# A mixture-of-experts block on one core: gate-up weights in transfers of 4 MB, the ring as four quads

## The chip, the cores and the metric

The kernel runs on one core of one Trainium2 chip. The metric is the device time of one execution in microseconds (us), on that core.

## What is computed

One layer in float32 on 256 rows of 1024 values. The first third (dilated attention, a state-space mixer, gates and an output product) is `x = x + mixed @ w_out`. The second, which this change is about, is a mixture of 32 experts of which every row uses four:

```python
def _moe(h, w_router, b_router, w_gate_up, b_gate_up, w_down, b_down):
    logits = (xt @ w_router + b_router).astype(jnp.float32)
    top_vals, top_idx = lax.top_k(logits, TOP_K)
    gate_w = jax.nn.softmax(top_vals, axis=-1)
...
    def expert_block(args):
        xb, e = args
        gu = xb @ w_gate_up[e] + b_gate_up[e]
        gate, up = gu[:, :D_EXPERT], gu[:, D_EXPERT:]
        gate = jnp.minimum(gate, SWIGLU_LIMIT)
        up = jnp.clip(up, -SWIGLU_LIMIT, SWIGLU_LIMIT)
        act = gate * jax.nn.sigmoid(SWIGLU_ALPHA * gate) * (up + 1.0)
        return act @ w_down[e] + b_down[e]
```

`w_gate_up[e]` is 1024 x 2048 float32 (8.4 MB) and `w_down[e]` is 1024 x 1024 (4.2 MB). All 32 experts are read, 402.7 MB in all.

## The kernel before, in words

**The weights and the ring.** An expert's weights are cut into 12 units of 2048 float32 on each of 128 partitions (1.05 MB): units 0 to 7 are gate-up, 8 to 11 are down. They go through 16 slots of the same size, used in turn: slot `(q * UNITS + u) % SLOTS`. Slots 0 to 11 are the tensor `ring`; 12 and 13 are `late` and 14 and 15 the first half of `XT_flat`, both in the tensor `rest`. `moe_weights` (L340) issues one transfer for two units (2.1 MB), so that a partition gets two neighbouring rows of `w_gate_up` or four of `w_down`: in both cases one contiguous run of 16 KB. Each pair of slots has its semaphore (`pair_full`, L154).

**Who issues.** SP issues all of them, in order. `refill` (L466) waits until `unit_used` says that the two units which held these slots are used up; TensorE raises it. Ahead of the loop, expert 0's units come as slots fall free from the first part of the kernel: 6 and 7 with 8 and 9 at L432, 10 and 11 at L450, then 2 and 3, 4 and 5, 0 and 1 (L456). Slots 0 to 4 are the slots of the prologue's weights; 14 and 15 hold `x1T` and `mT` until the output product and the router's product are done (`xo_done`, `partial_done`), 12 and 13 are free before that.

**Who uses them.** For each expert TensorE runs `expert` (L1395). The selected rows are gathered ahead into `XeT`, transposed (`gather`, L1362), by products with one-hot matrices; since a partition holds rows 2p and 2p+1 of a block of 256, the gather takes every second column of `h2`. The gate-up product has two halves of the output (`ch` 0 and 1) for each unit `kt`, 16 steps of four matrix instructions each, at L1401, in the order that `GATE_UP` gives:

```python
            GATE_UP = [(0, kt) for kt in range(LEAD)]
            for kt in range(KT - LEAD):
                GATE_UP += [(0, kt + LEAD), (1, kt)]
            GATE_UP += [(1, kt) for kt in range(KT - LEAD, KT)]
```

With LEAD = 4 this is 0 to 3 for `ch` 0; then 4, 5, 6, 7 for `ch` 0, each followed by 0, 1, 2, 3 for `ch` 1; then 4 to 7 for `ch` 1. A unit is used up at its `ch` 1 step. A step of `ch` 0 waits for its unit. Then come two down products (L1417) of two units each, with transposes (L1408), gathers for the next experts (L1367) and, after every second expert, a scatter (L1374) around them. Below, even experts are those with the scatter (0, 2, ..., 30), odd ones those without.

Of the kernel before, what the change touches and what calls it, by code (L numbers as in the profile page):

```python
# [20 lines left out]
P = 128  # L21
SEQ = 256
TT = SEQ // P
D = 1024
KT = D // P
# [30 lines left out]
def build(nc, a, consts, out):  # L56
    ctx = ExitStack()
    with ctx:
        ring = ctx.enter_context(nc.sbuf_tensor("ring", [P, RING * SLOT], F32))
        rest = ctx.enter_context(nc.sbuf_tensor("rest", [P, 28600], F32))  # L60
        cursor = {"ring": PRO * SLOT, "rest": 0}

        def sem(name):
            return ctx.enter_context(nc.semaphore(name))
# [6 lines left out]
        def part(region, at, n):  # L71
            return region[:, at:at + n]
# [18 lines left out]
        XT_flat = take("rest", 4 * 2048)  # L91
# [59 lines left out]
            "negmax_ready ex_ready route_ready rank_done wt_done wt_copied counted passes_known rstd2 acc_done summed "  # L151
            "out_stored").split()}
        slot_full = [sem(f"slot_full{i}") for i in range(PRO)]
        pair_full = [sem(f"pair_full{i}") for i in range(SLOTS // 2)]  # L154
        M = {n: sem("moe_" + n) for n in (
            "onehots sel_ready gathered xT gw_ready swt scatter_w up_gate half_done gmin clipped sigm act_ready act_trans actT "
            "y_low y_high unit_used iota_ready").split()}
# [100 lines left out]

        cursor["moe"] = 0
        after_BT = KT * SEQ + 4 * 2048 + 16 * P  # L260
        late = rest[:, after_BT:after_BT + 2 * SLOT]
        moe_flat = rest[:, after_BT + 2 * SLOT:after_BT + 3072 + 3072 + TT * VW]
        MOE_ROOM = 3072 + 3072 + TT * VW - 2 * SLOT

        def moe(n):
            at = cursor["moe"]
            cursor["moe"] += n
            assert cursor["moe"] <= MOE_ROOM
            return moe_flat[:, at:at + n]
# [6 lines left out]
        tri = part(qkT_flat, 2728, P)  # L276
        pick4 = moe(48)
        pick = pick4[0:96, :]
        XeT = [part(XT_flat, 4096, 1024).rearrange("p (k r) -> p k r", k=KT), moe(1024).rearrange("p (k r) -> p k r", k=KT)]
        acT = part(XT_flat, 6400, 512).rearrange("p (k r) -> p k r", k=KT)  # L280
        ysb = part(XT_flat, 5120, 1024)
        SW = part(XT_flat, 6144, SEQ)
        gain2 = part(XT_flat, 7168, D)
        iota2 = moe(CAP)
        iota32 = moe(32)
        ones = part(qkT_flat, 2856, P)
# [30 lines left out]
        wgu = a["w_gate_up"][0]  # L317
        wdn = a["w_down"][0]

        def slot_at(s):  # L320

            if s < RING:
                return ring[:, SLOT * s:SLOT * (s + 2)]
            return late if s < RING + 2 else part(XT_flat, 0, 2 * SLOT)

        def slot(q, u):

            s = (q * UNITS + u) % SLOTS
            return part(slot_at(s - s % 2), SLOT * (s % 2), SLOT)

        def landed(q, u):

            return pair_full[(q * UNITS + u) % SLOTS // 2]

        def full(q, u, group):

            turn = (q * UNITS + u) // SLOTS
            return landed(q, u), (group * (GROUP * UNITS // SLOTS) + turn + 1) * 16

        def moe_weights(sp, e, q, u):  # L340

            if u < KT:
                src = wgu[bass.ds(e, 1), P * u:P * (u + 2), :].rearrange("o (p i) n -> p (o i n)", i=2)
            else:
                src = wdn[bass.ds(e, 1), 2 * P * (u - KT):2 * P * (u - KT + 2), :].rearrange("o (p i) n -> p (o i n)", i=4)
            sp.dma_start(slot_at((q * UNITS + u) % SLOTS), src).then_inc(landed(q, u), 16)

        def table(eng, d, link):

# [37 lines left out]
        def _(sp):  # L387
# [40 lines left out]
            for n in range(PRO, n_units):  # L428
                if n == U_OUT - 1:

                    sp.wait_ge(S["y_done"], 1)
                    for u in range(PRO + 1, PRO + 5, 2):  # L432
                        moe_weights(sp, 0, 0, u)
                load_unit(n)
                if n == U_OUT:
                    sp.wait_ge(S["proj_done"], n_job)
                    sp.dma_start(x1[:, :, :], x_rows).then_inc(S["x_back"], 16)

                    sp.wait_ge(S["y_done"], 1)
# [10 lines left out]
            moe_weights(sp, 0, 0, UNITS - 2)  # L450
            sp.wait_ge(S["mixed_ready"], 4)
            for r in range(3):
                sp.dma_start(bgu[32 * r:32 * r + 32, :], a["b_gate_up"][0]).then_inc(S["bias_in"], 16)

            sp.wait_ge(S["z_ready"], 1)
            for u in (2, 4, 0):  # L456
                for s in range(u, min(u + 2, PRO)):
                    sp.wait_ge(*freed[max(range(s, n_units, PRO))])
                moe_weights(sp, 0, 0, u)

            moe_weights(sp, 1, 1, 0)
            sp.wait_ge(S["xo_done"], 4)
            sp.wait_ge(S["partial_done"], 1)
            moe_weights(sp, 1, 1, 2)

            def refill(n, e, q, u):  # L466

                sp.wait_ge(M["unit_used"], n * UNITS + (u + 2 - SLOTS))
                moe_weights(sp, e, q, u)

            for q in range(1, GROUP):
                for u in range(SLOTS - UNITS if q == 1 else 0, UNITS, 2):
                    refill(q, q, q, u)
            with sp.Fori(1, GROUPS) as g:
                for q in range(GROUP):
                    for u in range(0, UNITS, 2):
                        refill(g * GROUP + q, g * GROUP + q, q, u)
            sp.wait_ge(S["passes_known"], 1)
            fullest = sp.value_load(cnt_int[0:1, 0:1], min_val=0, max_val=SEQ)
            with sp.Fori(1, PASSES) as p:  # L480
                with sp.If(fullest > p * CAP):
                    with sp.Fori(0, GROUPS) as g:
                        for q in range(GROUP):
                            for u in range(0, UNITS, 2):
                                refill(p * EXPERTS + g * GROUP + q, g * GROUP + q, q, u)
                    sp.nop()
                with sp.Else():
                    sp.nop()
                sp.nop()
# [630 lines left out]
        def _(pe):  # L1120
# [241 lines left out]
            def gather(bank, half, ks):  # L1362

                for k in ks:
                    kt = 4 * half + k
                    for t in range(TT):
                        ins = mm(bank[:, 2 * CAP * k:2 * CAP * (k + 1)], h2[:, t, 2 * P * (kt // 2) + kt % 2:2 * P * (kt // 2 + 1):2],  # L1367
                                 G[:, t, :, :].rearrange("p u r -> p (u r)"), start=t == 0, stop=t == TT - 1)
                return ins

# [189 lines left out]
```

## Time and profile before

| | |
|---|---|
| median of 3 runs | 1254.34 us (1254.29 to 1255.33) |
| profiled execution | 1252.98 us |
| its span | 1251.2 us |
| TensorE busy | 1158.2 us, 93% |
| mean granted TensorE clock | 0.977 |
| bytes moved | 444.34 MB, 355 GB/s over the span |
| gate-up transfers | 128 of 2048 KB, 25.5 us from issue to landing |
| down transfers | 64 of 2048 KB, 28.7 us |

Busy time of an engine says how long it had work, not whether somebody waited for it. The chain of waits is followed back from the last instruction, at each step to what released it; the windows give busy time, granted clock and DMA share of a stretch. The time outside the span is 1.8 us.

### The profile page before, as it was taken

The numbers are of one execution on the slowest core, as the hardware profiler recorded it, in microseconds if no ns is written. First come the engines' busy times: TensorE is split into PE (matmuls) and PEld (weight loads), VectorE is DVE, ScalarE is ACT, GpSimd is POOL, SyncE is SP. The second block draws the span as 40 slices with busy tenths as digits, with TensorE's granted clock in tenths as the row PEclk, the third lists the DMA queues.
The fourth block names the chain that finished last, engine by engine and source line by source line (L and its number), as shares of the span: only waits on it lengthen the run. The fifth ranks groups of instructions, "written<-read, shape, count | busy, mean of one in ns | idle before, by whom it ended". The sixth has DMA issues, their size and how long they took to land.

```text
span 1251.2 us, 14783 instructions
## 1 busy us (share of the span) xinstructions
PE 1158.2 (93%) x5808; PEld 541.1 (43%) x5808; DVE 425.5 (34%) x810; ACT 213.9 (17%) x392; POOL 77.7 (6%) x86
## 2 busy tenths in 40 slices
PE   5599888999999999999899999989899999998997
PEld 4255776774444344334333333333343334333333
DVE  7668763435322223222222222222222222222222
ACT  3413434222111111111111011101111111010110
POOL 2764100002000000000000000000000000000000
PEclk9799998999999999999999999999999999999999
DMA  9954211558799999999999999999999999999994
GB/s 284 195 182 137 99 68 68 190 193 306 307 428 427 427 429 428 428 429 427 427 427 430 429 427 429 428 428 428 428 428 430 429 428 428 428 428 428 428 429 186
DMA packets 48049, 444.34 MB, mean 355 GB/s; under 512 B 7952, under 2 KB 9872, under 8 KB 23088
## 3 DMA queue, kind: packets, MB, share of 16 engines
q1 hardware_dynamic: 48016, 443.88, 86.7%
q8 instruction: 23, 0.38, 0.1%
q14 instruction: 10, 0.08, 0.0%
HBM read 442.68 MB, written 1.18 MB: 355 GB/s over the span
## 4 chain that ended last, share of the span: by engine, by line
PE 54%; DMA 36%; DVE 4%; SPq 3%; ACT 1%; issue 1%; DVEq 0%
PE bank L1401 22%; DMA ring<-w_gate_up 22%; DMA rest<-w_gate_up 12%; PE bank L1417 9%; PE bank L1255 4%; PE bank L1367 3%; PE bank L1374 3%; PE bank L1224 2%; PE bank L1300 2%; PE bank L1408 1%; DMA ring<-w_in 1%; PE bank L1294 1%; DVE ring L817 1%; PE bank L1211 1%; PE bank L1271 1%; PE bank L1245 1%
## 5 line engine op out<-in xcount | busy, mean ns | idle before, releaser
L1401 PE MATMUL bank<-ring,rest 128*64 128x512 f32 x1536 | 356.6, 604 | 16.6 <-DMA ring<-w_gate_up 16.1
L1401 PEld LDWEIGHTS bank<-ring,rest 128*64 128x64 f32 x1536 | 109.8, 139 | 238.8 <-issue 196.2
L505 ACT ACTIVATE rest<-bank 128x256 f32<-128x256 f32 (+3 forms) x198 | 94.4, 492 | 563.1 <-PE bank L1408 331.0
L1417 PE MATMUL bank<-ring,rest 128*64 128x512 f32 x768 | 175.4, 598 | 0.0
L1401 PE MATMUL bank<-rest 128*64 128x512 f32 x512 | 126.5, 605 | 18.3 <-DMA rest<-w_gate_up 18.3
L1036 DVE COPY rest<-bank 64x512 f32<-64x512 f32 x32 | 21.9, 683 | 318.3 <-PE bank L1417 318.3
L1011 DVE TENSOR_SCALAR rest<-bank 64x512 f32<-64x512 f32 x64 | 43.7, 683 | 177.1 <-PE bank L1401 177.1
L657 ACT ACTIVATE rest<-rest 64x512 f32<-64x512 f32 x64 | 40.0, 625 | 364.8 <-DVE rest L1011 364.8
L1367 PE MATMUL bank<-rest 128*128 128x128 f32 x544 | 94.2, 303 | 1.3 <-DVE rest L1001 1.3
L1367 PEld LDWEIGHTS bank<-rest 128*128 128x128 f32 x544 | 72.6, 195 | 44.8 <-issue 40.5
L1417 PEld LDWEIGHTS bank<-ring,rest 128*64 128x64 f32 x768 | 50.8, 136 | 88.8 <-issue 85.0
L1224 PE MATMUL bank<-ring,rest 128*128 128x512 f32 (+1 forms) x160 | 66.7, 576 | 18.1 <-DMA ring<-w_in 18.1
L1401 PEld LDWEIGHTS bank<-rest 128*64 128x64 f32 x512 | 36.3, 139 | 93.1 <-issue 63.6
L1028 DVE CAST rest<-rest 96x64 bf16 x32 | 6.1, 191 | 188.5 <-PE bank L1401 188.5
L1374 PE MATMUL bank<-rest 128*128 128x512 f32 x136 | 62.9, 605 | 0.8 <-DVE rest L1036 0.8
L1255 PE MATMUL bank<-rest,ring 128*128 128x256 f32 x256 | 60.4, 397 | 2.6 <-ACT rest L505 2.6
L1417 PE MATMUL bank<-rest 128*64 128x512 f32 x256 | 58.5, 598 | 0.0
L1255 PEld LDWEIGHTS bank<-rest,ring 128*128 128x128 f32 x256 | 50.4, 199 | 12.2 <-ACT rest L505 3.0
L1224 PEld LDWEIGHTS bank<-ring,rest 128*128 128x128 f32 x160 | 31.1, 198 | 50.7 <-issue 49.6
L1018 DVE TENSOR_TENSOR rest<-rest 64x512 f32<-64x512 f32 x64 | 43.7, 683 | 6.0 <-ACT rest L657 3.4
L1012 DVE TENSOR_SCALAR rest<-bank 64x512 f32<-64x512 f32 x64 | 44.4, 694 | 2.0
L1014 DVE SCALAR_TENSOR_TENSOR rest<-rest 64x512 f32<-64x512 f32 x64 | 43.7, 683 | 2.2
(251 smaller groups left out, 804.9 us busy)
## 6 DMA issues: line engine op xcount, KB each, us to landing
ring<-w_gate_up SPq DMA_DIRECT2D x96, 2048.0 KB, 25.5
ring<-w_down SPq DMA_DIRECT2D x48, 2048.0 KB, 28.7
rest<-w_gate_up SPq DMA_DIRECT2D x32, 2048.0 KB, 25.5
rest<-w_down SPq DMA_DIRECT2D x16, 2048.0 KB, 28.7
ring<-w_in SPq DMA_DIRECT2D x19, 1024.0 KB, 7.5
ring<-w_out SPq DMA_DIRECT2D x4, 1024.0 KB, 5.5
rest<-b_tr SPq DMA_DIRECT2D x4, 512.0 KB, 16.2
ring<-coef_rows SPq DMA_DIRECT2D x8, 256.0 KB, 10.7
```

Of the source, the lines that this page charges most:

```text
L505: copy = lambda o, i, **k: nc.scalar.activation(o, i, ACT.Copy, **k)
L657: nc.scalar.activation(m_sig[:, sl], m_gate[:, sl], ACT.Sigmoid, scale=1.702).then_inc(M["sigm"], 1)
L1011: V.tensor_scalar(m_gate[:, sl], banks[4 + ch][0:CAP, :], 7.0, None, ALU.min).then_inc(M["gmin"], 1)
L1012: V.tensor_scalar(m_up[:, sl], banks[4 + ch][CAP:2 * CAP, :], 7.0, -7.0, ALU.min, ALU.max).then_inc(M["clipped"], 1)
L1014: V.scalar_tensor_tensor(out=m_up[:, sl], in0=m_up[:, sl], scalar=1.0, in1=m_gate[:, sl], op0=ALU.add, op1=ALU.mult).then_inc(M["up_gate"], 1)
L1018: V.tensor_tensor(m_act[:, sl], m_up[:, sl], m_sig[:, sl], ALU.mult).then_inc(M["act_ready"], 1)
L1224: ins = mm(o, hT[:, kt, P * t:P * t + P], w, start=kt == 0, stop=kt == KT - 1)
L1255: ins = mm(bank[:, SEQ * (m % 2):SEQ * (m % 2) + SEQ], unit(U_GATE + 2 * c + kt // 4)[:, kt % 4, P * (m % 4):P * (m % 4) + P], hT[:, kt, : ...
L1367: ins = mm(bank[:, 2 * CAP * k:2 * CAP * (k + 1)], h2[:, t, 2 * P * (kt // 2) + kt % 2:2 * P * (kt // 2 + 1):2], G[:, t, :, :].rearrange(" ...
L1374: return mm(banks[n][:, :], SW[:, P * t:P * t + P], ysb[:, 512 * ch:512 * ch + 512], start=False, stop=False, skip_group_check=True)
L1401: ins = mm(banks[4 + ch][CAP * half:CAP * half + CAP, :], here[:, kt, CAP * b:CAP * b + CAP], slot(q, kt)[:, D * half + 512 * ch:D * half ...
L1417: ins = mm(banks[7][CAP * half:CAP * half + CAP, :], acT[:, kt, :], w[:, 512 * half:512 * half + 512], start=kt == 0, stop=kt == KT - 1)
```

## The change

- Gate-up weights come in transfers of four units (4.2 MB), four neighbouring rows to a partition, which is one contiguous run of 32 KB. Down weights stay as they were, two units and runs of 16 KB.
- The 16 slots are four quads. Slots 12 to 15 are now the whole of `XT_flat`; `late` is gone, and `XeT`, `acT`, `ysb`, `SW` and `gain2` move into room that is free by then.
- A quad has one semaphore for a gate-up transfer or for the first down transfer in it, and a second one for the second down transfer.
- SP waits for four free units ahead of a gate-up transfer. In the start-up, units 6 and 7 are no longer loaded early: 4 to 7 come together after `out_unit_used` 2, 0 to 3 after `xo_done`, and expert 1's 0 to 3 after `xo_done` and `partial_done`.
- The gather takes every fourth column of `h2`.

```diff
-        pair_full = [sem(f"pair_full{i}") for i in range(SLOTS // 2)]
+        quad_full = [sem(f"quad_full{i}") for i in range(SLOTS // 4)]
+        down_full = [sem(f"down_full{i}") for i in range(SLOTS // 4)]
...
-        late = rest[:, after_BT:after_BT + 2 * SLOT]
...
         def slot(q, u):
 
             s = (q * UNITS + u) % SLOTS
-            return part(slot_at(s - s % 2), SLOT * (s % 2), SLOT)
+            return part(ring, SLOT * s, SLOT) if s < RING else part(XT_flat, SLOT * (s - RING), SLOT)
...
         def landed(q, u):
 
-            return pair_full[(q * UNITS + u) % SLOTS // 2]
+            quad = (q * UNITS + u) // 4 % (SLOTS // 4)
+            return quad_full[quad] if u < KT + 2 else down_full[quad]
...
+        def moe_gate_up(sp, e, q, u):
+
+            src = wgu[bass.ds(e, 1), P * u:P * (u + 4), :].rearrange("o (p i) n -> p (o i n)", i=4)
+            sp.dma_start(span(q, u, 4), src).then_inc(landed(q, u), 16)
+
+        def moe_down(sp, e, q, u):
+
+            src = wdn[bass.ds(e, 1), 2 * P * (u - KT):2 * P * (u - KT + 2), :].rearrange("o (p i) n -> p (o i n)", i=4)
+            sp.dma_start(span(q, u, 2), src).then_inc(landed(q, u), 16)
...
                     sp.wait_ge(S["y_done"], 1)
-                    for u in range(PRO + 1, PRO + 5, 2):
-                        moe_weights(sp, 0, 0, u)
+                    moe_down(sp, 0, 0, KT)
...
-            for u in (2, 4, 0):
-                for s in range(u, min(u + 2, PRO)):
+            for u in (4, 0):
+                for s in range(u, min(u + 4, PRO)):
                     sp.wait_ge(*freed[max(range(s, n_units, PRO))])
-                moe_weights(sp, 0, 0, u)
-
-            moe_weights(sp, 1, 1, 0)
+                moe_gate_up(sp, 0, 0, u)
+
             sp.wait_ge(S["xo_done"], 4)
             sp.wait_ge(S["partial_done"], 1)
-            moe_weights(sp, 1, 1, 2)
-
-            def refill(n, e, q, u):
-
-                sp.wait_ge(M["unit_used"], n * UNITS + (u + 2 - SLOTS))
-                moe_weights(sp, e, q, u)
+            moe_gate_up(sp, 1, 1, 0)
+
+            def refill(n, e, q, first=0):
+
+                for u in range(first, KT, 4):
+                    sp.wait_ge(M["unit_used"], n * UNITS + (u + 4 - SLOTS))
+                    moe_gate_up(sp, e, q, u)
+                for u in range(KT, UNITS, 2):
+                    sp.wait_ge(M["unit_used"], n * UNITS + (u + 2 - SLOTS))
+                    moe_down(sp, e, q, u)
...
-                        ins = mm(bank[:, 2 * CAP * k:2 * CAP * (k + 1)], h2[:, t, 2 * P * (kt // 2) + kt % 2:2 * P * (kt // 2 + 1):2],
+                        ins = mm(bank[:, 2 * CAP * k:2 * CAP * (k + 1)], h2[:, t, 4 * P * (kt // 4) + kt % 4:4 * P * (kt // 4 + 1):4],
```

**SP, between the last prologue weights and expert 1's down weights.** The rows are SP's issues in their order, with the semaphores each waits for. The first fence is the kernel before.

```order
L346 DMA ring<-w_down 128x4096 [waits pmax_ready]
L453 DMA rest<-b_gate_up 32x2048 [waits mixed_ready]
L453 DMA rest<-b_gate_up 32x2048 x2
L346 DMA ring<-w_gate_up 128x4096 [waits out_unit_used,ys_done,z_ready]
L346 DMA ring<-w_gate_up 128x4096 [waits out_unit_used]
L346 DMA ring<-w_gate_up 128x4096 [waits xo_done,out_unit_used]
L346 DMA rest<-w_gate_up 128x4096
L346 DMA rest<-w_gate_up 128x4096 [waits partial_done,xo_done]
L346 DMA ring<-w_gate_up 128x4096 [waits moe_unit_used] x2
L346 DMA ring<-w_down 128x4096 [waits moe_unit_used] x2
```

The second is the change, in the same place.

```order
L349 DMA ring<-w_down 128x4096 [waits pmax_ready]
L455 DMA rest<-b_gate_up 32x2048 [waits mixed_ready]
L455 DMA rest<-b_gate_up 32x2048 x2
L344 DMA ring<-w_gate_up 128x8192 [waits out_unit_used,z_ready]
L344 DMA ring<-w_gate_up 128x8192 [waits ys_done,out_unit_used,xo_done]
L344 DMA rest<-w_gate_up 128x8192 [waits partial_done,xo_done]
L344 DMA ring<-w_gate_up 128x8192 [waits moe_unit_used]
L349 DMA ring<-w_down 128x4096 [waits moe_unit_used] x2
```

Seven gate-up transfers of two units became four of four, one of which holds units 6 and 7, which were loaded further up before. Expert 1's units 4 to 7 have one wait on `unit_used` where there were two.

**TensorE, the gate-up product of expert 1.** The rows start at its second group of bias products; a row whose names hold `ring` reads a slot in that tensor. Before:

```order
L1401 MATMUL bank<-rest 64x512 [waits pair_full6,moe_xT]
...
L1401 MATMUL bank<-rest 64x512 [waits pair_full7]
...
L1401 MATMUL bank<-ring,rest 64x512 [waits pair_full0]
L1401 MATMUL bank<-ring,rest 64x512
L1401 MATMUL bank<-rest 64x512 x2
...
L1401 MATMUL bank<-ring,rest 64x512 [waits pair_full1]
L1401 MATMUL bank<-ring,rest 64x512
L1401 MATMUL bank<-rest 64x512 x2
L1401 MATMUL bank<-ring,rest 64x512 x8
```

And in the change:

```order
L1403 MATMUL bank<-rest 64x512 [waits quad_full3,moe_xT]
...
L1403 MATMUL bank<-rest 64x512 [waits quad_full3]
...
L1403 MATMUL bank<-ring,rest 64x512 [waits quad_full0]
L1403 MATMUL bank<-ring,rest 64x512
L1403 MATMUL bank<-rest 64x512 x2
...
L1403 MATMUL bank<-ring,rest 64x512 [waits quad_full0]
L1403 MATMUL bank<-ring,rest 64x512
L1403 MATMUL bank<-rest 64x512 x2
L1403 MATMUL bank<-ring,rest 64x512 x8
```

The instructions and their order are the same. The fifth step (unit 4) now waits for what the seventh (unit 6) waited for.

## Rows read from the trace of the kernel before

**Rows 1.** The page, 40 equal slices of the span: TensorE busy, DMA busy, bytes.
```profile
PE   5599888999999999999899999989899999998997
...
DMA  9954211558799999999999999999999999999994
GB/s 284 195 182 137 99 68 68 190 193 306 307 428 427 427 429 428 428 429 427 427 427 430 429 427 429 428 428 428 428 428 430 429 428 428 428 428 428 428 429 186
```

**Rows 2.** The chain of waits, last experts to the end: start, length in us, what.
```profile
1164.56 3.68 PE bank L1401 x16
1168.39 25.50 DMA rest<-w_gate_up
1193.93 3.68 PE bank L1401 x16
1197.76 25.48 DMA ring<-w_gate_up
...
1223.29 7.09 PE bank L1401 x32
```

**Rows 3.** Windows: length, busy of five engines, granted clock, DMA share, GB/s.
```profile
305.00:320.00 15.00, 11.90 (x98) 8.18 (x98) 9.39 (x35) 6.18 (x13) 5.89 (x3) 1.00 1.01 406
321.00:329.00 8.00, 8.00 (x40) 2.79 (x38) 0.88 (x5) 0.83 (x1) 0.00 (x0) 1.00 0.12 27
330.00:350.00 20.00, 20.00 (x94) 8.80 (x92) 6.07 (x9) 3.37 (x7) 0.00 (x0) 1.00 0.99 423
```

**Rows 4.** SP's issues in order of time: start, length, engine, line, transfers.
```profile
304.44 3.36 SPq L346 DMA_DIRECT2D rest<-w_gate_up  x2
327.80 0.33 SPq L346 DMA_DIRECT2D ring<-w_gate_up  x1
331.24 0.33 SPq L346 DMA_DIRECT2D ring<-w_gate_up  x1
```

**Rows 5.** The chain of waits, experts 0 to 8, gate-up products.
```profile
320.68 13.95 PE bank L1401 x64
...
349.80 13.73 PE bank L1401 x64
...
375.05 13.73 PE bank L1401 x64
...
403.95 13.73 PE bank L1401 x64
...
541.23 10.33 PE bank L1401 x48
```

**Rows 6.** Windows with runs of 2 KB, of 4 KB and of 16 KB.
```profile
103.00:107.00 4.00, 4.00 (x11) 1.80 (x10) 3.86 (x15) 1.19 (x1) 0.00 (x0) 1.00 1.05 403
204.50:208.50 4.00, 0.80 (x4) 0.37 (x2) 2.13 (x4) 3.92 (x13) 0.00 (x0) 0.92 1.01 415
900.00:1000.00 100.00, 97.03 (x450) 38.65 (x452) 26.32 (x46) 11.39 (x23) 0.00 (x0) 0.98 1.01 428
```

**Rows 7.** TensorE in order of time, expert 30's gate-up product; idle before in brackets.
```profile
1182.99 3.60 PE L1401 MATMUL bank<-ring,rest 128*64 128x512 f32 x16
1189.03 1.08 PE L1401 MATMUL bank<-rest 128*64 128x512 f32 x4 [2.44 <-DMA rest<-w_gate_up]
1189.94 1.03 PE L1401 MATMUL bank<-ring,rest 128*64 128x512 f32 x4
...
1193.93 1.08 PE L1401 MATMUL bank<-rest 128*64 128x512 f32 x4 [1.24 <-DMA rest<-w_gate_up]
```

**Rows 8.** The chain where expert 12's gate-up product goes on after a wait.
```profile
660.45 12.22 PE bank L1401 x48
```

**Rows 9.** A window inside that stretch (columns as in rows 3).
```profile
661.80:665.20 3.40, 3.40 (x12) 0.93 (x8) 0.89 (x5) 0.00 (x0) 0.00 (x0) 0.50 1.01 429
```

**Rows 10.** Two lines' weight loads: ns min/median/max, first and last start, forms.
```profile
L1367 PEld LDWEIGHTS bank<-rest x544: 192/196/197, 315.9 to 1237.5; 128*128 128x128 f32 x182
...
L1408 PEld LDWEIGHTS bank<-rest x256: 192/213/216, 335.2 to 1236.8; 64*128 64x128 f32 x128
```

More of the change, by code:

```diff
@@ L278, in build @@
         pick = pick4[0:96, :]
[L279 to L283, printed above, removed]
+        XeT = [part(CT_flat, 1024, 1024).rearrange("p (k r) -> p k r", k=KT), moe(1024).rearrange("p (k r) -> p k r", k=KT)]
+        acT = part(raw_flat, 256, 512).rearrange("p (k r) -> p k r", k=KT)
+        ysb = part(CT_flat, 0, 1024)
+        SW = part(raw_flat, 0, SEQ)
+        gain2 = part(CT_flat, 2048, D)
         iota2 = moe(CAP)
@@ L318, in build, with span @@
         wdn = a["w_down"][0]
[L320 to L324, printed above, removed]
         def slot(q, u):
             s = (q * UNITS + u) % SLOTS
-            return part(slot_at(s - s % 2), SLOT * (s % 2), SLOT)
+            return part(ring, SLOT * s, SLOT) if s < RING else part(XT_flat, SLOT * (s - RING), SLOT)
+        def span(q, u, n):
+            s = (q * UNITS + u) % SLOTS
+            return part(ring, SLOT * s, SLOT * n) if s < RING else part(XT_flat, SLOT * (s - RING), SLOT * n)
         def landed(q, u):
-            return pair_full[(q * UNITS + u) % SLOTS // 2]
+            quad = (q * UNITS + u) // 4 % (SLOTS // 4)
+            return quad_full[quad] if u < KT + 2 else down_full[quad]
         def full(q, u, group):
             turn = (q * UNITS + u) // SLOTS
[L338 to L346, printed above, removed]
+            turns = GROUP * UNITS // SLOTS
+            return landed(q, u), (group * turns + turn + 1) * 16 if u < KT + 2 else (group + 1) * 16
+        def moe_gate_up(sp, e, q, u):
[4 more added lines that the diff above has]
+            sp.dma_start(span(q, u, 2), src).then_inc(landed(q, u), 16)
         def table(eng, d, link):
@@ L449, in _ @@
             sp.wait_ge(S["pmax_ready"], 8)
-            moe_weights(sp, 0, 0, UNITS - 2)
+            moe_down(sp, 0, 0, UNITS - 2)
             sp.wait_ge(S["mixed_ready"], 4)
@@ L455, in _ @@
             sp.wait_ge(S["z_ready"], 1)
-            for u in (2, 4, 0):
-                for s in range(u, min(u + 2, PRO)):
+            for u in (4, 0):
+                for s in range(u, min(u + 4, PRO)):
                     sp.wait_ge(*freed[max(range(s, n_units, PRO))])
-                moe_weights(sp, 0, 0, u)
-            moe_weights(sp, 1, 1, 0)
+                moe_gate_up(sp, 0, 0, u)
             sp.wait_ge(S["xo_done"], 4)
             sp.wait_ge(S["partial_done"], 1)
-            moe_weights(sp, 1, 1, 2)
-            def refill(n, e, q, u):
-                sp.wait_ge(M["unit_used"], n * UNITS + (u + 2 - SLOTS))
-                moe_weights(sp, e, q, u)
+            moe_gate_up(sp, 1, 1, 0)
[6 more added lines that the diff above has]
+                    moe_down(sp, e, q, u)
             for q in range(1, GROUP):
-                for u in range(SLOTS - UNITS if q == 1 else 0, UNITS, 2):
-                    refill(q, q, q, u)
+                refill(q, q, q, 4 if q == 1 else 0)
             with sp.Fori(1, GROUPS) as g:
                 for q in range(GROUP):
-                    for u in range(0, UNITS, 2):
-                        refill(g * GROUP + q, g * GROUP + q, q, u)
+                    refill(g * GROUP + q, g * GROUP + q, q)
             sp.wait_ge(S["passes_known"], 1)
@@ L483, in _ @@
                         for q in range(GROUP):
-                            for u in range(0, UNITS, 2):
-                                refill(p * EXPERTS + g * GROUP + q, g * GROUP + q, q, u)
+                            refill(p * EXPERTS + g * GROUP + q, g * GROUP + q, q)
                     sp.nop()
```

## The prediction

> **What bounds the kernel now.** I read the page's slices first. TensorE is busy for eight or nine tenths of almost every slice and looks like the bound, but from slice 12 on the DMA row is at 9 and the rate does not leave 427 to 430 GB/s until the last slice [rows 1]. The last part of the chain of waits decides: it runs from one gate-up transfer's issue to its landing, through four steps of the gate-up product, to the next issue, and at the end through one more transfer and the last expert's work [rows 2]. TensorE's matrix work starts again at 1164.56 and at 1193.93 after the same pair of two successive experts, 29.37 us apart, for twelve units: six transfers of 4.895 us, 12.58 MB in 29.37 us, 428.5 GB/s. TensorE needs less. Expert 0's gate-up product starts at 320.68 and expert 8's at 541.23 [rows 5], 27.6 us each on weights that had been loaded ahead.
>
> So the end is a sum of three: when the stream starts to flow without a break, its bytes by its rate, and what TensorE does after the last gate-up transfer has landed. The windows give the first: the queue is full from 305 to 320, nearly empty from 321 to 329 (27 GB/s) and full from 330 on [rows 3]. The break is a full ring. SP had issued expert 1's first four units by 307.8, all 16 slots were taken, and the next issue, at 327.80, waited for units 0 and 1 of expert 0 [rows 4]. After 330 the queue does not run dry. The change touches all three terms.
>
> **Term 1, the start of the stream.** SP now waits for four free units ahead of expert 1's second quad. Units 0 and 1 are free after 8 of the 16 steps, 0 to 3 after 12. The trace shows both times: the issue at 327.80 waited for the first two, the one at 331.24 for the next two [rows 4]. The same bytes lie in the ring when it stops (16 units), so the stream goes on 331.24 - 327.80 = 3.44 us later: **+3.4**. TensorE must not be late by then: quad 0 is issued at 304.1, when the output product ends, as units 0 and 1 were, and has 4.9 us more to move; 305 + 10 is before 320.68, with 4 to 5 us left even if a transfer on an empty queue lands some 2 us behind its bytes. Quad 1 of expert 0 comes after the output product's second pair, near 290, into an idle queue. Both at nothing. Units 6 and 7 leave their early place, where no one waited behind them. The next narrow place is expert 2's second quad. It needs expert 1's units 0 to 3, free at 349.80 + 10.33 = 360.1 [rows 5]; the queue then holds, from 331.24 plus 1.4 us (now it is 327.80 to the first bytes just after 329), four units, four of down and four more at 2.45 us each, until 362. A cushion of half a microsecond with the same 1.4 us to start; if it is missed, 0.5 us more. I take nothing and keep 0.5.
>
> **Term 2, the end.** The last gate-up transfer lands at 1223.24, and TensorE then has 8 steps, 7.09 us, of expert 31's gate-up product left [rows 2]. With a quad it may not do the steps of units 4 and 5 until units 6 and 7 are there too: 12 steps in place of 8. Twelve in a run took 10.33 us [rows 5]; the four more are 3.44 us, the time between the two issues of term 1. What follows them is the same. **+3.4**. The down weights land 4.9 and 9.8 us after, as now, ahead of their use.
>
> **Term 3, the rate.** What does a run cost beyond its bytes? The windows give the rate of a busy queue: 403 / 1.05 = 384 GB/s with runs of 2 KB and 415 / 1.01 = 411 with runs of 4 KB [rows 6]; 428.5 with 16 KB from above. For one of 16 engines that is 85.3, 159.5 and 611.8 ns a run. From 4 to 16 KB, 12288 bytes more take 452.3 ns, 36.8 ns a thousand; a run of 4 KB would take 150.8 by that and takes 8.7 more, one of 2 KB takes 9.9 more. Some 9 ns a run. A transfer of two units has 8 runs on each engine, 72 ns above its bytes. A quad has 8 runs in place of 16 and saves 72 ns, whether the cost belongs to the run or to the transfer. Behind the restart there are 61 quads of gate-up (64 less three): 61 x 0.072 = 4.4 us. **-4.4**. Bounds: if the run of 32 KB is cut in two on its way, 0; if all that lies above the bytes went, 61 x 0.144 = 8.8. A loss too is not excluded, since no run above 16 KB is in the trace: as its bound I take the spread of the slices, 427 to 430 or 0.7%, of the 600 us of gate-up: 4 us.
>
> **The gather** reads every fourth column where it read every second. The transposes at L1408 read every fourth already, and their weight loads take 213 ns at the median against the gather's 196 [rows 10]. The gather has 544 loads over 32 experts, 17 each: 17 x 17 ns is 0.3 us an expert, on an engine that waits for DMA in each of them. Only the last expert's can be seen, 0 to 0.3 us; I take 0. Fewer issues on SP give nothing, as nobody waits for SP to issue: its next transfers stand ready 25 us before they land [rows 2].
>
> Sum so far: 3.4 + 3.4 - 4.4 = **+2.4 us**.
>
> **Term 4, the clock.** Expert 30 waits twice now, 2.44 and 1.24 us of idle TensorE [rows 7]. With a quad it waits once. Now 7.3 us lie between the end of its first four steps (1182.99 + 3.60) and the landing of units 6 and 7 (1193.9); those four steps end 3.4 us later against the stream, since by term 2 the expert ahead of it does too, and nothing can be done in between: one idle time of about 3.9 us. What such a time can do is in the trace. In expert 12 the twelve steps after a wait took 12.22 us and not 10.33 [rows 5, 8], and the granted clock there is 0.50, 1.2 GHz in place of 2.4 [rows 9]. That costs 1.9 us of TensorE. The slack of the odd experts hides it (25.3 us of work from 349.80 to 375.05 in a period of 29.2), but an even one has 28.9 (375.05 to 403.95) and little slack [rows 5]. So if the clock falls behind expert 30's wait, expert 31 comes to its last quad 1.9 - 0.3 = 1.6 us late: **+1.6**. In the profiled execution it did not fall there: the steps behind that wait ran 0.9 us apart [rows 7]. With one longer idle time I expect it there 7 times in 10.
>
> The Trainium skill (TensorE: Matmul & The Clock Gate, Why this matters for your kernels) asks for no long idle gaps between bursts of matrix work, since the clock falls back behind them. By this rule the sum has term 4 for certain, +4.0; without it +2.4. The 0.50 in expert 12 agrees with the rule; expert 30's two shorter waits with no fall behind them don't contradict it.
>
> **The number.** The sum goes against the profiled execution, 1252.98 us: 1255.4 without the clock term, 1257.0 with it. The median of the runs stands 1.36 us above that execution; that is about the size of one clock drop at the end, which those runs may have had already. From the median, 1256.7 to 1258.3. I take **1257.3**, 3.0 us or 0.24% over the median. A difference of about 0.2%, 2.5 us, is what a measurement of this kernel can tell from none.
>
> **Rivals.**
>
> A. *The run's price is larger, and the rate pays for both waits.* It decides where a quad saves more than 6.9 / 61 = 113 ns, not 72. Against it is the line through three run lengths; for it, that this line bounds the whole overhead at 144 ns. At that bound the sum is 6.9 - 8.8 = -1.9, 1252.4: no difference that can be told. With the clock term, 1253.9. Chance 0.15.
>
> B. *The change doesn't do what it says: runs of 32 KB are cut.* The two waits stay, the gain goes: +6.9, 1261.2, and up to 1262.8 with the clock. For it, nothing above 16 KB is in the trace; against it, a straight line up to there. Chance 0.12.
>
> C. *Longer runs are slower,* by up to 4 us: 1261 to 1265, 1267 with the clock. Chance 0.05.
>
> D. *Transfers have a fixed price, and halving their number gives it back.* The Trainium skill (SBUF — State Buffer, The DMA setup-cost knee) says that every transfer pays a roughly fixed 2 us or so besides its bytes, which would be an estimate of 120 us for 61 fewer. By the trace six transfers in 29.37 us leave no more than 72 ns for each above its bytes, so in a full queue that price is hidden. What would be left of it is a queue that starts or lands faster, some 2 us at the break in term 1 and more only if the queue ran dry often: 1252 and below. Chance 0.03.
>
> My own case has 0.65. Its own range is 1255.0 to 1259.0, from term 3 at 3 to 6 us and term 4 at 0 to 1.6, against the execution or the median.
>
> **How the numbers follow.** My case lies across the line at 1256.85: I give it 0.40 above and 0.25 within. B and C are above (0.17), A within (0.13) with a little beyond (0.02), D below (0.03). So slower 0.57, within 0.2% 0.38, faster 0.05. The range takes in my case, A with its clock term and the lower half of B: 1253.6 to 1261.4; left out are C, D, and the ends of A and B.
>
> **What would show it.** Right: the first window without DMA ends near 332.6, not 329; the issue of expert 1's second quad is near 331.2; successive quads of the same place land 29.22 us apart, not 29.37, and the slices say 430 to 431; expert 31 has 12 steps behind the last landing, 10.5 us; each even expert shows one wait of some 4 us and often a clock of 0.50 behind it. Wrong: a period of 29.37 (B) or of 29.1 and less (A); gaps in the DMA row after 333; TensorE waiting for expert 0's quad at 320.

## The result, and the profile after

The changed kernel takes 1267.46 us at the median of four runs (1265.88 to 1269.83) against 1254.61 us, a ratio of 1.0103 with a 95% interval of 1.0087 to 1.0119: 12.9 us slower, where the prediction had 3.0 and a range that ended at 1261.4. The profiled execution took 1269.83 us, the longest of the four, and its span is 1268.0.

The first thing to look at is who waits. These are the page's slices after, as in [rows 1].

```profile
PE   5599888999999999999999999999999999999997
...
DMA  9953211358699999999999999999999999999992
GB/s 270 190 192 136 98 67 67 141 195 316 274 400 432 430 431 434 431 430 409 416 430 427 430 430 430 430 430 430 434 430 432 434 430 432 430 431 424 430 430 87
```

DMA is faster in most slices from the 13th on (430 to 434 GB/s, not 427 to 430) and has holes in others (409, 416, 424). The eights that TensorE had from the 21st slice on, where it waited for DMA, are gone. The page's chain of waits says it in one line: before, 54% of the chain was TensorE and 36% DMA; after, this.

```profile
PE 87%; DVE 4%; DMA 4%; SPq 3%; ACT 1%; issue 0%; DVEq 0%
PE bank L1403 34%; PE bank L1419 18%; PE bank L1369 11%; PE bank L1376 5%; PE bank L1257 3%; PE bank L1410 3%; PE bank L1226 2%; PE bank L1302 2%; DMA rest<-w_gate_up 2%; DMA ring<-w_in 1%; PE bank L1296 1%; PE bank L1427 1%; DVE ring L819 1%; PE bank L1213 1%; PE bank L1273 1%; SPq L402 1%
```

The gate-up stream has left the chain but for 2%. What came in is L1369, which was L1367, the gather: 3% before, 11% now. Its loads, as in [rows 10]:

```profile
L1369 PEld LDWEIGHTS bank<-rest x544: 308/329/332, 317.8 to 1253.6; 128*128 128x128 f32 x182
...
L1410 PEld LDWEIGHTS bank<-rest x256: 192/213/215, 341.3 to 1252.6; 64*128 64x128 f32 x128
```

329 ns where it was 196. The transposes at L1410 (L1408 before), which read every fourth column in both kernels, still take 213. The chain over two experts, 1 (odd) and 2 (even), shows what that makes of an expert:

```profile
357.25 13.73 PE bank L1403 x64
370.98 1.13 PE bank L1369 x4
...
384.34 13.73 PE bank L1403 x64
398.08 1.13 PE bank L1369 x4
...
415.09 5.14 PE bank L1403 x23
```

Two experts take 415.09 - 357.25 = 57.84 us of TensorE, where they took 403.95 - 349.80 = 54.15 [rows 5]. A group of four gather instructions takes 1.13 us, and took 0.67:

```profile
363.53 0.67 PE bank L1367 x4
```

The rest is unchanged.

The excess of 16.8 us in the two spans divides like this. The first gate-up product begins at 326.28, not 320.68: +5.6, of which 3.7 is the first gather (7.7 us in place of 4.0) and 1.9 came before it. The granted clock was 0.50 in a part of that gather, but the loads are enough for the 3.7: eight gather instructions at full clock take 2.06 us in place of 1.14 further on, which for 32 makes 3.7. The 1.9 can't be put down to the change: the first gather begins at 315.89 in the kernel before, at 314.71 and at 317.17 in the two runs below that differ from it only in the gather. From the first gate-up product to the end of the last down product it is 1254.10 + 3.61 - 326.28 = 931.4 us, where it was 1237.87 + 3.61 - 320.68 = 920.8: +10.6. What follows adds 0.6. The rows are the last down product after, and then before:

```profile
1254.10 3.61 PE bank L1419 x16
```

```profile
1237.87 3.61 PE bank L1417 x16
```

### The profile page after: what moved, and what is told of

It is laid out like the page before. It is cut to its first block, busy times and chain, and to the rows that moved or that the text cites. A ratio compares the mean times of both kernels' runs of the same rounds, so it can differ in the third digit from the quotient of the medians.

```text
span 1268.0 us, 14560 instructions
## 1 busy us (share of the span) xinstructions
PE 1207.4 (95%) x5808; PEld 605.0 (48%) x5808; DVE 424.1 (33%) x810; ACT 214.0 (17%) x392; POOL 78.0 (6%) x86
## 4 chain that ended last, share of the span: by engine, by line
PE 87%; DVE 4%; DMA 4%; SPq 3%; ACT 1%; issue 0%; DVEq 0%
PE bank L1403 34%; PE bank L1419 18%; PE bank L1369 11%; PE bank L1376 5%; PE bank L1257 3%; PE bank L1410 3%; PE bank L1226 2%; PE bank L1302 2%; DMA rest<-w_gate_up 2%; DMA ring<-w_in 1%; PE bank L1296 1%; PE bank L1427 1%; DVE ring L819 1%; PE bank L1213 1%; PE bank L1273 1%; SPq L402 1%
## 5 line engine op out<-in xcount | busy, mean ns | idle before, releaser
L1403 PE MATMUL bank<-ring,rest 128*64 128x512 f32 x1536 | 347.5, 594 | 0.2 <-ACT rest L507 0.2
L1419 PE MATMUL bank<-ring,rest 128*64 128x512 f32 x768 | 175.4, 598 | 0.0
L1369 PE MATMUL bank<-rest 128*128 128x128 f32 x544 | 157.1, 419 | 1.3 <-DVE rest L1003 1.3
L1369 PEld LDWEIGHTS bank<-rest 128*128 128x128 f32 x544 | 135.5, 325 | 44.8 <-issue 40.5
L1403 PE MATMUL bank<-rest 128*64 128x512 f32 x512 | 123.4, 592 | 0.4 <-DMA rest<-w_gate_up 0.4
L1419 PEld LDWEIGHTS bank<-ring,rest 128*64 128x64 f32 x768 | 50.8, 136 | 88.8 <-issue 85.0
L1419 PE MATMUL bank<-rest 128*64 128x512 f32 x256 | 58.5, 598 | 0.0
## 6 DMA issues: line engine op xcount, KB each, us to landing
ring<-coef_rows SPq DMA_DIRECT2D x8, 256.0 KB, 10.6
```

Of the source, the lines that this page charges most:

```text
L1369: ins = mm(bank[:, 2 * CAP * k:2 * CAP * (k + 1)], h2[:, t, 4 * P * (kt // 4) + kt % 4:4 * P * (kt // 4 + 1):4], G[:, t, :, :].rearrange(" ...
L1403: ins = mm(banks[4 + ch][CAP * half:CAP * half + CAP, :], here[:, kt, CAP * b:CAP * b + CAP], slot(q, kt)[:, D * half + 512 * ch:D * half ...
L1419: ins = mm(banks[7][CAP * half:CAP * half + CAP, :], acT[:, kt, :], w[:, 512 * half:512 * half + 512], start=kt == 0, stop=kt == KT - 1)
```

## The experiments

Each was timed in five rounds against the kernel before, unless it says otherwise. The runs of the kernel before lie between 1251.9 and 1259.1 us in these timings, so that a difference of 1 us between two of the medians says nothing.

**Every second column again.** The first question was whether the gather alone is the cause, or the quads too.

```diff
-h2[:, t, 4 * P * (kt // 4) + kt % 4:4 * P * (kt // 4 + 1):4]
+h2[:, t, 2 * P * (kt // 2) + kt % 2:2 * P * (kt // 2 + 1):2]
```

> The changed kernel with the gather reading every second column of h2 again, as in the kernel before. It leaves out that the gathered rows fit the new layout of the weights, so the products pair the wrong rows. Theory G (the gather's weight loads, which went from 196 to 329 ns, are what the prediction missed): the loads are back at 196 ns, TensorE waits for DMA again, and the three other terms of the prediction hold: 1256 to 1258.5 us, period of two experts 58.44 us. Rival R (the quads themselves cost it, since the ring runs empty between them): 1262 us or more, with gaps in the DMA row and loads at 196 ns.

1257.31 us, ratio 1.0021 (1.0010 to 1.0032), loads at 196 ns. It is the prediction's number for the whole change, and rival R falls. The three terms can be read from the profile. SP's issue of expert 1's second quad:

```profile
333.00 0.33 SPq L344 DMA_DIRECT2D ring<-w_gate_up  x1
```

The first gate-up product began at 322.44 here, 1.76 later than before, and 331.24 + 1.76 is 333.00: the restart is 3.44 us late against it, as term 1 has it [rows 4]. The end of the chain, as in [rows 2]:

```profile
1195.51 7.11 PE bank L1403 x32
...
1202.78 21.92 DMA ring<-w_gate_up
...
1224.74 10.52 PE bank L1403 x48
```

12 steps and 10.52 us behind the last landing, not 8 and 7.09: 3.43, term 2. The two starts behind a landing are 1224.74 - 1195.51 = 29.23 us apart, not 29.37: term 3. From the restart's issue to the last gate-up landing it is 1224.70 - 333.00 = 891.7 us, where it was 1223.24 - 327.80 = 895.4: 3.7 us less, not 4.4. Its rate in a window is 432 GB/s where [rows 6] has 428:

```profile
900.00:1000.00 100.00, 95.22 (x434) 37.05 (x430) 23.09 (x45) 10.49 (x21) 0.00 (x0) 0.97 1.01 432
```

There is a fourth difference, for which the prediction had no term. The first gather took 5.58 us in place of 4.02 with the same loads, and the granted clock in it was 0.50, where it was 1.00 in the kernel before. It is most of the 1.76 above.

```profile
316.10 5.58 PE bank L1369 x32
```

```profile
318.00:320.00 2.00, 2.00 (x11) 2.00 (x11) 0.00 (x0) 0.58 (x1) 0.00 (x0) 0.50 1.21 524
```

**The same step in the kernel before.** The other half of the test: only the gather changed.

```diff
-h2[:, t, 2 * P * (kt // 2) + kt % 2:2 * P * (kt // 2 + 1):2]
+h2[:, t, 4 * P * (kt // 4) + kt % 4:4 * P * (kt // 4 + 1):4]
```

> The kernel before with only the gather's columns changed to every fourth; it leaves out that the gathered rows fit the weights. Theory G: loads at 329 ns, the first gather 3.7 us longer, each expert's 1.85 us longer. Two experts then take TensorE 57.85 us against 58.74 of DMA, so the bulk stays hidden; the stream starts 3.7 us late, up to 5.6 with a fall of the clock as in the changed kernel, and the last expert's three groups of four add 1.4: 1259.5 to 1262 us. If the loads are harmless without the quads (rival R) 1254.6.

1266.7 us, ratio 1.0099 (1.0085 to 1.0114), 12.7 us over the kernel before: the whole loss without one line of the ring changed.

```profile
L1367 PEld LDWEIGHTS bank<-rest x544: 308/330/333, 314.7 to 1249.8; 128*128 128x128 f32 x182
```

But 1259.5 to 1262 was expected. I had compared 57.85 us with the DMA's 58.74 for two experts and called the bulk hidden. TensorE doesn't have 58.74. It begins with 16 units loaded ahead and in 920.8 us does 32 experts, 28.78 each; it needs 16 x 54.15 and 3.6 for one set of bias products, 870.0. Free are 50.8 us, 1.6 an expert. The gather takes (57.84 - 54.15) / 2 = 1.85 more of each, 59 us in all. So 8.2 us come through, and the first gather's 3.7 come on top: 11.9 of the 12.7. No wait for DMA stands in the chain of this run from the first gate-up product to the end.

**A step of three,** to see whether this is a knee.

```diff
-h2[:, t, 2 * P * (kt // 2) + kt % 2:2 * P * (kt // 2 + 1):2]
+h2[:, t, 3 * P * (kt // 4) + kt % 3:3 * P * (kt // 4 + 1) + kt % 3:3]
```

> The kernel before with the gather reading every third column (gathered rows don't fit the weights). It takes half of the load's extra time: 261 ns, where 196 is the old and 329 the slow one. Theory K (a knee): in the kernel before TensorE has 28.78 us an expert from its first gate-up product to its last down product and needs 27.1, so some 1.6 us an expert is free; every fourth column took 1.85 and passed it, every third takes about 1.0 and stays below. Then only the first gather (1.9) and the last expert's three groups (0.7) show: 1257 us, with waits on DMA all through. Rival F (the extra shows in proportion, each expert): half of the 12.7 us of every fourth, 1261 us.

1257.68 us, ratio 1.0019 (1.0010 to 1.0028), as theory K has it. Loads took 261 ns and a group of four 0.90 us. Half of the extra time cost 2.8 us, all of it 12.7. The chain has waits on DMA again, the last of them for expert 30:

```profile
1172.43 25.02 DMA rest<-w_gate_up
...
1197.49 7.09 PE bank L1401 x32
1204.58 0.89 PE bank L1367 x4
```

**What makes a load slow.** The kernel before; the four column blocks of a gather differ, and the transposes of `x1` read every fourth column. The wrong columns are gathered and transposed: the run is for the durations alone.

```diff
-                                        x1[:, t, P * (4 * half + j):P * (4 * half + j + 1)], ident[:, :])
+                                        x1[:, t, 512 * half + j:512 * half + 512:4], ident[:, :])
...
+                        if k == 0:
+                            ins = mm(o, h2[:, t, 0:512:4], g_all, start=t == 0, stop=t == TT - 1)
+                        elif k == 1:
+                            ins = mm(o, h2[0:64, t, 0:512:4], G[0:64, t, :, :].rearrange("p u r -> p (u r)"), start=t == 0, stop=t == TT - 1)
+                        elif k == 2:
+                            ins = mm(o, h2[:, t, 0:384:3], g_all, start=t == 0, stop=t == TT - 1)
+                        else:
+                            ins = mm(o, h2[:, t, 0:1024:8], g_all, start=t == 0, stop=t == TT - 1)
```

> The kernel before with its weight loads varied in kind, for the durations alone; it leaves out that gathered rows and transposes take the right columns. Of the four column blocks of a gather, one reads every fourth column over 128 partitions, one every fourth over 64, one every third and one every eighth over 128; the transposes of x1 read every fourth column over 128 partitions. Theory S (the step alone decides: up to 8 bytes from one value to the next a load runs at full speed, at 12 and more it is slow): every third, fourth and eighth near 329 ns or more, over 64 partitions as well. Theory P (the number of partitions decides, since the transposes of the activations, over 64, took 213 ns with every fourth): 64 partitions near 213, the transposes of x1 slow too. Theory M (a product in float32 loads otherwise than a transpose does): the block over 64 partitions is slow like the others and the transposes of x1 stay near 213 ns.

One run, 1261.92 us. The loads, ns min/median/max (the 128x128 at the end is partitions by columns):

```profile
L1369 PEld LDWEIGHTS bank<-rest x136: 307/329/332, 315.5 to 1237.5; 128*128 128x128 f32 x136
...
L1371 PEld LDWEIGHTS bank<-rest x136: 305/326/356, 316.6 to 1239.1; 64*128 64x128 f32 x136
...
L1373 PEld LDWEIGHTS bank<-rest x136: 251/261/331, 317.8 to 1243.6; 128*128 128x128 f32 x136
...
L1375 PEld LDWEIGHTS bank<-rest x136: 313/334/336, 318.7 to 1245.3; 128*128 128x128 f32 x136
...
L1329 PEld LDWEIGHTS bank<-rest x16: 196/212/220, 303.0 to 305.2; 128*128 128x128 f32 x16
```

In order: every fourth over 128 partitions 329; every fourth over 64 partitions 326; every third 261; every eighth 334; and the transposes with every fourth over 128 partitions 212. Theory P falls, since 64 partitions are as slow as 128. The numbers are those of theory M. But 212 ns is not a transpose without a penalty. The same transposes with neighbouring columns are in the kernel before:

```profile
L1329 PEld LDWEIGHTS bank<-rest x16: 138/141/144, 303.4 to 305.5; 128*128 128x128 f32 x16
```

A step of four costs a transpose's load 212 - 141 = 71 ns, and a product's 329 - 192 = 137 (192 is the load of neighbouring columns, in the next runs). So both kinds pay for the step, as theory S has it, the transpose about half as much from a lower start; S took a step of 3 for as slow as 4, and it lies between.

**h2 in the gather's order,** the cure that leaves nothing out. GpSimd's first multiply can write h2 so that the gather reads neighbours. The first form wrote in order and read with a step of four.

```diff
-                ins = nc.gpsimd.tensor_tensor(h2[:, t, :], x1[:, t, :], gain2, ALU.mult)
+                ins = nc.gpsimd.tensor_tensor(h2[:, t, :].rearrange("p (b i q) -> p b i q", i=4, q=P), x1[:, t, :].rearrange("p (b q i) -> p b i q", i=4, q=P), gain2.rearrange("p (b q i) -> p b i q", i=4, q=P), ALU.mult)
...
+                        ins = mm(bank[:, 2 * CAP * k:2 * CAP * (k + 1)], h2[:, t, P * kt:P * (kt + 1)],
```

> The changed kernel with h2 stored in the order in which the gather reads it, so that each load takes 128 neighbouring columns; GpSimd's first multiply writes it so, reading every fourth value. Nothing left out. Theory G: the same time as with every second column, 1256 to 1258.5 us, with 196 ns or less a load, and up to 1.5 us more if GpSimd's strided reads delay h2. Rival R: 1262 us or more. Rival L (it is not the step but something else about the new gather): loads stay near 329 ns and the time near 1267.

1260.92 us, ratio 1.0053 (1.0040 to 1.0066), loads at 192 ns, so that rival L falls.

```profile
L1369 PEld LDWEIGHTS bank<-rest x544: 186/192/333, 317.4 to 1244.2; 128*128 128x128 f32 x182
```

It is 3.6 us over every second column, more than expected. GpSimd's two multiplies, and VectorE in the same stretch:

```profile
301.24 8.10 POOL L1114 TENSOR_TENSOR rest<-rest 128x1024 f32<-128x1024 f32 x2 [169.54 <-DVE rest L952]
```

```profile
305.67 3.69 DVE L964 TENSOR_SCALAR rest<-rest 128x2 f32<-128x2 f32 x1
```

4 us each in place of 2.4, and a VectorE instruction on two values, 0.7 us before, took 3.69 beside them. It stands on the way to the router. The first gate-up product began at 324.44, 2.0 us later than with every second column; the rest of the 3.6 is not shown.

The second form reads in order and writes with a step of 128 (`"p (b i q) -> p b q i"` for h2).

> The changed kernel with h2 written by GpSimd's first multiply in the order in which the gather reads it; nothing left out, no quad split. Theory: loads at 192 ns, GpSimd's multiply at 2.4 us as before, so the time of the run with every second column, 1257.4 us; the run with strided reads was 3 us above it because its multiply took 4 us and held VectorE.

1257.74 us, ratio 1.0024 (1.0013 to 1.0034): the time of every second column, with nothing left out. The two multiplies took 4.72 us together, as before, and the VectorE instruction 1.36.

**Quads with short runs,** for the price of the run alone, with every second column.

```diff
-            src = wgu[bass.ds(e, 1), P * u:P * (u + 4), :].rearrange("o (p i) n -> p (o i n)", i=4)
-            sp.dma_start(span(q, u, 4), src).then_inc(landed(q, u), 16)
+            src = wgu[bass.ds(e, 1), P * u:P * (u + 4), :].rearrange("o (j p i) n -> p (o j) (i n)", j=2, i=2)
+            sp.dma_start(span(q, u, 4).rearrange("p (j n) -> p j n", j=2), src).then_inc(landed(q, u), 16)
```

> The changed kernel with each 4 MB transfer made of two runs of 16 KB a partition, in the row order of the kernel before, and the gather reading every second column. Nothing left out. It has the quads and their waits but not the long runs. By terms 1 and 2 of the prediction 6.9 us over the kernel before, 1261.5 us, and up to 1263 with the clock; against the run with every second column and long runs 4.4 us more if the price belongs to the run, 0.0 to 0.5 more if it belongs to the transfer. Rival R: 1262 or more and no difference between the two.

1262.24 us, ratio 1.0060 (1.0048 to 1.0072): by the ratio 7.5 us over the kernel before, by the medians 8.3, from the quads and their waits alone, where 6.9 to 8.4 was expected. Against the run with long runs it is 4.9 more. The end of its chain:

```profile
1177.10 22.06 DMA rest<-w_gate_up
...
1199.20 13.16 PE bank L1403 x48
```

This start is 1199.20 - 1169.84 = 29.36 us behind the one before it, which is the 29.37 of the kernel before but for 0.01 and not 29.23, and the rate from 900 to 1000 us is 428 GB/s again. So the price of 9 ns lies with the run and not with the transfer. Of the 4.9 us a part may be the clock, which fell here behind expert 30's wait: 13.16 us for twelve steps, where every second column had none of it there.

**Splitting second quads.** A second quad in two transfers of two units, 16 KB runs, with a wait and a semaphore each, undoes a wait of terms 1 or 2. SPLIT names the experts of each four.

```diff
+                    if u == 4 and q in SPLIT:
+                        for h in range(2):
+                            sp.wait_ge(M["unit_used"], n * UNITS + (u + 2 * h + 2 - SLOTS))
+                            moe_half(sp, e, q, u, h)
+                        continue
...
+                    if ch == 0 and q in SPLIT and kt in (4, 5):
+                        pe.wait_ge(early[q], (p * GROUPS + g + 1) * 16)
```

With SPLIT = (1,):

> The changed kernel with the gather reading every second column (gathered rows don't fit the weights' layout), and with the second quad of every second of four experts (1, 5, ...) in two transfers of two units, runs of 16 KB, each with its own wait on free units and its own semaphore. That undoes term 1 of the prediction: expert 1's units 4 and 5 are issued some 3.4 us ahead of 6 and 7. Eight quads lose their long runs, 8 x 0.072 = 0.6 us. Theory: 1257.3 - 3.4 + 0.6 = 1254.5 us. If the start of the stream doesn't matter 1257.9.

1258.65 us, ratio 1.0028 (1.0016 to 1.0040). No gain at the median. Most of the earlier restart was lost again at once. The next whole quads are expert 2's, and here the DMA ran low ahead of both (issued at 350.68 and 361.41): 370 GB/s over 18 us, where the run with whole quads had 432. First this run, then that one:

```profile
348.00:366.00 18.00, 18.00 (x90) 6.48 (x86) 4.73 (x8) 1.23 (x2) 0.00 (x0) 1.00 0.93 370
```

```profile
348.00:366.00 18.00, 18.00 (x89) 6.30 (x86) 4.27 (x7) 1.68 (x3) 0.00 (x0) 1.00 1.02 432
```

That is 62 GB/s over 18 us, 1.1 MB or 2.6 us of the 3.44. Expert 30's last quad landed 1.1 us earlier than with whole quads. From there TensorE came to the end without another wait, and the twelve steps behind that landing took 12.22 us:

```profile
1172.04 22.30 DMA rest<-w_gate_up
...
1194.39 12.22 PE bank L1416 x48
```

That is term 4. The granted clock from 1196.4 to 1198.4 was 0.50:

```profile
1197.00:1198.00 1.00, 1.00 (x6) 0.30 (x4) 0.82 (x5) 0.00 (x0) 0.00 (x0) 0.50 1.04 442
```

With SPLIT = (3,):

> As the last, but the second quad of every fourth expert (3, 7, ..., 31) is split. That undoes term 2 of the prediction: the last expert has 8 steps left behind its last landing and not 12. Theory: 1257.3 - 3.4 + 0.6 = 1254.5 us. If the end doesn't matter 1257.9.

1257.57 us, ratio 1.0020 (1.0008 to 1.0031): no gain either. Again there is no wait behind expert 30's landing. TensorE had waited 3.74 us for it, the clock did not fall, and the twelve steps took 10.52 us:

```profile
1193.05 1.08 PE L1416 MATMUL bank<-rest 128*64 128x512 f32 x4 [3.74 <-DMA rest<-w_gate_up]
```

Term 2 had looked at one expert. Expert 30 holds the end as fast as 31 does, since it takes 28.9 us in a period of 29.2. With SPLIT = (2, 3):

> The changed kernel with the gather reading every second column (gathered rows don't fit), second quads split for the third and the fourth of every four experts, so for 30 and 31. Splitting 31 alone gave nothing, because TensorE then came from expert 30's landing without a wait. Theory W (two experts make the end, the even one with 28.9 us of work in a period of 29.2): 8 steps behind expert 30's landing too, so the end comes 3.4 us earlier, less 16 x 0.072 = 1.2 us of long runs given up: from 1257.4 to 1255.2 us, and in the profile 8 steps behind both landings. Rival: 1257.4 or more, something else makes the end.

1255.16 us, ratio 1.0005 (0.9996 to 1.0014), 2.2 us less than whole quads, the time that was expected. The profile is another than expected. It has no landing with 8 steps behind it for 30 or 31: TensorE's last wait was for expert 28's whole quad, and with a fall of the clock behind it TensorE had work from there to the end.

```profile
1111.36 23.89 DMA ring<-w_gate_up
...
1135.29 12.82 PE bank L1416 x48
```

So in this execution the end was made one even expert further ahead.

**All of it together,** nothing left out. First with strided writes and SPLIT = (1, 3), which leaves expert 30 whole.

> The changed kernel, nothing left out, with h2 stored in the order in which the gather reads it, written so by GpSimd's first multiply, which reads in the natural order and writes with a step of 128 (the run with strided reads had its multiply at 4 us in place of 2.4 and held a VectorE instruction for 3 us), and with the second quads of both kinds of expert split. Theory: loads at 192 ns, both waits undone, 1.2 us of the long runs given up: 1257.3 - 6.9 + 1.2 = 1251.6 us, 2 to 3 us below the kernel before. If strided writes cost GpSimd as much as strided reads, 1 to 3 us more, which is about the kernel before.

1258.45 us, ratio 1.0030 (1.0018 to 1.0042): 7 us over the expectation. Its profile shows the same end as e2_split1: a wait for expert 30's whole quad, then 12.08 us for twelve steps. With SPLIT = (1, 2, 3):

> As packw, with the second quads of all experts but the first of every four split (1, 2, 3, 5, ...); nothing left out. It keeps the long runs for 39 of the 61 quads behind the restart, 39 x 0.072 = 2.8 us, and gives back both waits of the prediction: if both terms are what they were taken for, 1254.6 - 2.8 = 1251.8 us; if the restart is worth nothing (splitting expert 1 alone gave nothing) 1255.2.

1253.43 us, ratio 0.9995 (0.9986 to 1.0003), 4.3 us less than whole quads. It is the best of the runs, and can't be told from the kernel before. Here expert 31 waits last, with 8 steps behind its landing. By the expectation the long runs that are left would give 2.8 us, and the medians are 1.4 apart; what took back the rest is not shown.

## Why the prediction was wrong, by its steps

- **The gather** is the step that failed: "0 to 0.3 us; I take 0". It was priced by L1408, a transpose, which reads every fourth column at 213 ns. The gather is a product, and its load went to 329. Two errors met there. The first was the price. The 17 ns between 213 and 196 lay between two kinds of instruction, each with a step of its own, and not between two steps. The trace of the kernel before had a pair of one kind, the transposes at L1329 with neighbouring columns (141 ns) and those at L1408 (213): 72 ns, which for 17 loads makes 1.2 us an expert by estimate and not 0.3. And the row was taken for both ends of the range. The second was that the cost was called hidden without the size of what hides it. The "engine that waits for DMA in each of them" has 1.6 us an expert to give, and the gather took 1.85. The kernel before with that step alone loses 12.7 us.
- **Term 1** (+3.4): the issue is 3.44 us late in a_every2's profile, and the queue stayed full behind it. What undoing it is worth is another number: with expert 1 alone split, 2.6 of the 3.44 us were lost at expert 2's quads, of which the prediction had called the second narrow. Splits of 1, 2 and 3 gained 1.7 us over 2 and 3 with 0.6 given up, but these two runs differ in the gather too, and the gain is not settled to less than 1.
- **Term 2** (+3.4): 3.43 in the profile. Its mechanism was half told. The last expert does not make the end alone: expert 30's whole quad held it in e2_split3, and expert 28's in e2_split23.
- **Term 3** (-4.4): the run with cut runs is 4.9 us over the one without. Period 29.23, predicted 29.22; over the whole stream 3.7 us in one profile. Rivals A, B and C fall with it, and D, since half as many transfers with cut runs gave nothing back.
- **Term 4** (+1.6 seven times in ten): the clock fell behind expert 30's wait for a whole quad in the profiles of a_packed, a_runs16, e2_split1, packw and packw_split, and didn't in a_every2 and e2_split3: five of seven. The waits were 2.6 to 4.1 us in these five and 3.74 in e2_split3; in a_every2 it was 1.29, not 3.9. The changed kernel hardly waited (0.36). Twelve steps took 12.1 to 13.2 us with the fall and 10.5 without. So the chance and the size were about right, on few executions.
- **The sum without the gather** was 1257.3, and the runs without its cost gave 1257.31 and 1257.74. The mechanism of terms 1 to 3 is borne out, and the agreement to a tenth is in part luck. In a_every2's profiled execution the span is 5.2 us over that of the kernel before: 3.44 - 3.7 + 3.43 for the three terms, no clock fall behind expert 30, 1.76 at the start, most of it the first gather's clock, for which the prediction had no term, and 0.3 behind the gate-up steps.
- **The forecast of what would show it** named the windows, the period and the waits, and for the gather nothing.

The Trainium skill (SBUF — State Buffer, Specifications) has the rule that I didn't weigh: SBUF is read in lines of 16 bytes and needs two hits in a line for full bandwidth. The runs agree with it. A step of two float32 values has two in a line and loads in 196 ns, almost as fast as neighbours (192); a step of four has one, 329 ns, and a step of eight about the same, 334; a step of three lies between, 261. A transpose's load goes from 141 to 212 ns with a step of four. With that rule a slower gather would have been a rival in the prediction, with its upper end open.

## What to carry to other kernels

When a layout moves, follow it to every operand that reads it, and price each by two rows of the same kind of instruction, with the step and without; where there is none, leave the upper end open. "It is hidden" is a number too: the time between an engine's first and last work, less what it needs, by the repeats. And where two engines are near parity, a wait taken away at the last item may leave the one before it in charge, and one taken away at the first may come back at the second.

## What the hardware showed that I had not expected

- A float32 product's weight load of 128 columns takes 192 ns with neighbouring values, 196 with every second, 261 with every third, 329 with every fourth and 334 with every eighth; 326 with every fourth over 64 partitions. A transpose's load takes 141 with neighbours and 212 with every fourth.
- A run of 32 KB in place of 16 KB raised a busy queue from 428 to 432 GB/s, and transfers of 4 MB with runs of 16 KB left it at 428.
- Behind expert 30's wait of 2.6 to 4.1 us the granted clock fell to 0.50 in five of six profiled executions.
- GpSimd's multiply of 1024 values took 4 us with a step of four in what it reads and 2.4 with a step of 128 in what it writes. Beside the first a VectorE instruction of 0.7 us took 3.69.
